# Two transformer blocks on one core: the order of the opening, four multiplications between the first block's layers, and one softmax step in the pooling

## The chip, the cores and the metric

One core of a Trainium2 chip runs the whole program. The metric is the device time of one execution in microseconds (us), lower is better; of several executions the median is given.

## What is computed

The reference runs two blocks one after the other on 256 positions of 1024 channels, all in fp32. The change touches only the first block. It has two layers, and each layer works on two streams of 256 positions, the latent `x` and the context `ctx` (512 columns together):

```python
sa, ca, ga, sm, cm, gm = ada_params(c_lat, w_ada[l], b_ada[l])   # silu(c) @ w_ada + b_ada, six parts
h  = modulate(rms_norm(x, g_mix[l]), sa, ca)                     # norm * (1 + scale) + shift
u, q, k, v = split_heads(h @ w_in[l])
...
mix = concat([pool_mixer(u, ...), head_out(o_att, ...)])
x = x + ga * (mix @ w_out[l])
x = x + gm * sq_relu_mlp(modulate(rms_norm(x, g_mlp[l]), sm, cm), w_mlp1[l], w_mlp2[l])
```

The first product of the program is therefore `h @ w_in[0]`. It needs the norm of the input, the shift and scale that come from the condition vector and eight chunks of `w_ada`, and the first chunks of `w_in`. The second block (two sequence mixers and two convolutional feed-forward parts) is not touched.

## The kernel before, in words

Activations lie transposed in on-chip memory, as 8 channel tiles of 128 channels by 512 columns. Each fp32 product is made of three products of shorter operands: weights and activations are split into a high part (ScalarE copies it out, `w_hi`, `h_hi`) and a rest (VectorE subtracts, `w_lo`, `h_lo`), and TensorE adds hi·hi, hi·lo and lo·hi.

The weights come as one stream of 190 chunks of 1 MB (1024 input channels by 256 output columns; `w_raw` has four slots, `w_hi` and `w_lo` two). SyncE issues the transfers in a fixed order, and from chunk 4 on it waits for a slot whose rest is made (`lo_ready`). A chunk is split in two parts of four channel tiles each (`split_hi` L1254, `split_lo` L1779), each with its own semaphore. The transfers of one queue are worked off in the order of issue.

Every engine's program is written out by hand, so an instruction that waits holds back all behind it on its engine. The order is that of the functions below.

**The opening.** SyncE (L368) issues the inputs, the vectors (332 KB), the constants (712 KB), the modulation chunks 0 and 1, the weight chunks 0 and 1, the modulation chunks 2 to 7, and the weight chunks 2 and 3. Modulation chunks go in pairs, one pair for a group of two channel tiles:

- `first_ada(n)` (PE, L838) multiplies chunk n with the condition vector, 8 short products. The two of a pair add up in one place; `first_row(group)` (DVE, L2045) copies the sums out, `first_columns(group)` (PE, L849) turns them into columns, and its namesake on DVE (L2050) adds the bias and makes the factor of two channel tiles.
- `first_raw(t)` (DVE, L2062) multiplies channel tile t with that factor and with the norm, which `norm_broadcast(0)` (PE, L681) has spread over the partitions; `first_hi(t)` (ACT, L1423) and `first_lo(t)` (DVE, L2071) make the two parts.
- `first_tile(k, n)` (PE, L859) is the product of channel tile k with weight chunk n, 6 products of 512 columns.
- `keep_busy` (PE, L877) is a run of products that nothing reads.

The order on TensorE around the first product is:

```python
            first_ada(0)
            norm_broadcast(0)
            first_ada(1)
            first_columns(0)
            keep_busy(3, 4)
            first_ada(2)
            pe.wait_ge(lam_exp, 1)
            first_tile(0, 0)
            first_tile(0, 1)
            first_ada(3)
```

**The pooling of the first layer.** `pooling` goes through 8 pieces m. TensorE makes two products a piece, ScalarE copies (`pool_y`, `h_hi`), VectorE makes the rest (`h_lo`, L1911). `between` names steps of the attention that stand between pieces: on VectorE `weights(0)` after piece 2 and `weights(1)` after piece 6. TensorE starts the third scores, `score(2)` (L736), only when the rest of all 8 pieces is made (`po_lo`).

**Between the layers of the first block.** `norm_gap(2, 10, 1, 1, 3)` (L690) sums the squares of the last channel tiles, multiplies four modulation chunks and spreads the norm; then `tile_pairs` (L550) multiplies each channel tile with two weight chunks as soon as the tile is there.

## Time and profile before

| | |
|---|---|
| three runs | 1599.64 us median (1599.47 to 1600.46) |
| the profiled execution | 1601.88 us |
| its span in the profile | 1600.0 us |
| TensorE busy | 1561.6 us, 98% |
| VectorE, ScalarE busy | 1097.9 us, 752.3 us |
| mean granted TensorE clock | 0.995 |

The span is the time from the first to the last record; the profiled execution took 1.88 us more than that. The granted clock is the share of full speed that TensorE was given; 1.00 is 2.4 GHz and 0.50 is 1.2 GHz.

### The profile page before, as it was taken

The numbers are of one execution on the slowest core, as the hardware profiler recorded it, in microseconds if no ns is written. First come the engines' busy times: TensorE is split into PE (matmuls) and PEld (weight loads), VectorE is DVE, ScalarE is ACT, GpSimd is POOL, SyncE is SP. The second block draws the span as 40 slices with busy tenths as digits, with TensorE's granted clock in tenths as the row PEclk, the third lists the DMA queues.
The fourth block names the chain that finished last, engine by engine and source line by source line (L and its number), as shares of the span: only waits on it lengthen the run. The fifth ranks groups of instructions, "written<-read, shape, count | busy, mean of one in ns | idle before, by whom it ended". The sixth has DMA issues, their size and how long they took to land.

```text
span 1600.0 us, 27587 instructions
## 1 busy us (share of the span) xinstructions
PE 1561.6 (98%) x11282; PEld 1418.5 (89%) x11282; DVE 1097.9 (69%) x1683; ACT 752.3 (47%) x1082; POOL 105.6 (7%) x106
## 2 busy tenths in 40 slices
PE   8999999999999999999999999999999998999998
PEld 5797687888888887978999999999999998999998
DVE  4844748555574755767665668658787889887786
ACT  4213734223231333265444455666564668665554
POOL 0100000000000000000000010201020200020110
PEclk9999999999999999999999999999999999999999
DMA  9752254333333333325544543235555544555551
GB/s 396 308 230 79 81 213 180 107 137 124 131 136 126 131 110 126 133 79 211 185 169 172 194 174 107 84 130 189 181 184 185 183 159 158 187 182 187 184 183 54
DMA packets 36239, 258.83 MB, mean 162 GB/s; under 512 B 4055, under 2 KB 4056, under 8 KB 5168
## 3 DMA queue, kind: packets, MB, share of 16 engines
q1 hardware_dynamic: 29664, 211.85, 37.0%
q0 software_dynamic: 6480, 45.63, 7.6%
q8 instruction: 70, 1.15, 0.3%
q14 instruction: 25, 0.20, 0.0%
HBM read 256.41 MB, written 1.05 MB: 161 GB/s over the span
## 4 chain that ended last, share of the span: by engine, by line
PE 87%; DVE 7%; ACT 3%; issue 2%; DMA 1%; SPq 0%; DVEq 0%; ACTq 0%
PE ps L502 16%; PE ps L504 16%; PE ps L503 16%; PE ps L538 4%; PE ps L540 4%; PE ps L539 4%; PE ps L610 2%; PE ps L611 2%; PE ps L612 2%; PE ps L626 1%; PE ps L519 1%; PE ps L521 1%; PE ps L520 1%; DMA ada_r<-in_w_ada 1%; DVE w_lo L1786 1%
## 5 line engine op out<-in xcount | busy, mean ns | idle before, releaser
L1265 ACT ACTIVATE w_hi<-w_raw 128x1024 fp32r<-128x1024 f32 x380 | 398.1, 1056 | 535.3 <-PE ps L504 272.7
L1786 DVE TENSOR_TENSOR w_lo<-w_raw,w_hi 128x1024 fp32r<-128x1024 f32 x380 | 467.1, 1233 | 167.8 <-ACT w_hi L1265 164.4
L502 PE MATMUL ps<-h_hi,w_hi 128*128 128x256 f32 (+1 forms) x1552 | 474.5, 306 | 5.2 <-issue 2.8
L504 PE MATMUL ps<-h_hi,w_lo 128*128 128x256 f32 (+1 forms) x1552 | 471.5, 304 | 0.0
L503 PE MATMUL ps<-h_lo,w_hi 128*128 128x256 f32 (+1 forms) x1552 | 471.5, 304 | 0.0
L502 PEld LDWEIGHTS ps<-h_hi,w_hi 128*128 128x128 f32 x1552 | 296.5, 191 | 21.0 <-issue 5.0
L504 PEld LDWEIGHTS ps<-h_hi,w_lo 128*128 128x128 f32 x1552 | 296.5, 191 | 12.1
L503 PEld LDWEIGHTS ps<-h_lo,w_hi 128*128 128x128 f32 x1552 | 296.6, 191 | 11.7
L538 PE MATMUL ps<-g_hi,w_hi 128*128 128x256 f32 (+1 forms) x448 | 140.4, 313 | 0.0
L539 PE MATMUL ps<-g_lo,w_hi 128*128 128x256 f32 (+1 forms) x448 | 140.4, 313 | 0.0
L540 PE MATMUL ps<-g_hi,w_lo 128*128 128x256 f32 (+1 forms) x448 | 140.4, 313 | 0.0
L2009 DVE SCALAR_TENSOR_TENSOR x<-ps,ada,x 128x256 f32<-128x256 f32 x120 | 50.9, 478 | 89.7 <-PE ps L540 60.3
L502 PE MATMUL ps<-g_hi,w_hi 128*128 128x256 f32 (+1 forms) x368 | 111.5, 303 | 0.0
L504 PE MATMUL ps<-g_hi,w_lo 128*128 128x256 f32 (+1 forms) x368 | 111.0, 302 | 0.0
L503 PE MATMUL ps<-g_lo,w_hi 128*128 128x256 f32 (+1 forms) x368 | 110.9, 301 | 0.0
L2480 DVE SCALAR_TENSOR_TENSOR conv_y<-ffn_s,vec,conv_y 128x255 f32<-128x255 f32 x192 | 95.7, 539 | 7.5 <-ACT conv_y L1666 5.7
L610 PE MATMUL ps<-w_hi,h_hi 128*128 128x256 f32 x320 | 92.1, 288 | 0.0
L611 PE MATMUL ps<-w_hi,h_lo 128*128 128x256 f32 x320 | 90.5, 283 | 0.0
L612 PE MATMUL ps<-w_lo,h_hi 128*128 128x256 f32 x320 | 90.5, 283 | 0.0
L540 PEld LDWEIGHTS ps<-g_hi,w_lo 128*128 128x128 f32 x448 | 85.5, 191 | 5.0
L538 PEld LDWEIGHTS ps<-g_hi,w_hi 128*128 128x128 f32 x448 | 85.5, 191 | 5.0
L539 PEld LDWEIGHTS ps<-g_lo,w_hi 128*128 128x128 f32 x448 | 85.5, 191 | 5.0
(375 smaller groups left out, 2510.5 us busy)
## 6 DMA issues: line engine op xcount, KB each, us to landing
w_raw<-in_w_stream SPq DMA_DIRECT2D x190, 1024.0 KB, 4.8
ada_r<-in_w_ada POOLq DMA_DIRECT2D x20, 1024.0 KB, 5.3
ada_g<-in_w_ada POOLq DMA_DIRECT2D x16, 1024.0 KB, 7.2
ada_r<-in_w_ada SPq DMA_DIRECT2D x4, 1024.0 KB, 15.9
ada_g<-in_w_ada SPq DMA_DIRECT2D x4, 1024.0 KB, 26.5
ada_s<-in_w_ada POOLq DMA_DIRECT2D x4, 1024.0 KB, 5.1
x<-in_x_in SPq DMA_DIRECT2D x2, 1024.0 KB, 6.0
pmat<-in_pool_mats POOLq DMA_DIRECT2D x2, 1024.0 KB, 7.5
```

Source lines behind the costliest of these rows:

```text
L502: mm(o, wh, hi[:, k, cols], start=(k == 0), stop=False)
L503: mm(o, wh, lo[:, k, cols], start=False, stop=False)
L504: last = mm(o, wl, hi[:, k, cols], start=False, stop=(k == KT - 1))
L538: mm(o, wh, hi[:, k, cols], start=(k == 0), stop=False)
L539: mm(o, wh, lo[:, k, cols], start=False, stop=False)
L540: last = mm(o, wl, hi[:, k, cols], start=False, stop=(k == KT - 1))
L610: mm(o, h_hi[:, k, t], w_hi[:, s, k, :], start=(k == 0), stop=False)
L611: mm(o, h_lo[:, k, t], w_hi[:, s, k, :], start=False, stop=False)
L612: last = mm(o, h_hi[:, k, t], w_lo[:, s, k, :], start=False, stop=(k == KT - 1))
L1265: A(w_hi[:, n % 2, k, :].rearrange("p k n -> p (k n)"), w_raw[:, n % 4, k.start * CH:k.stop * CH], ACT.Copy)\
L1786: TT(w_lo[:, n % 2, k, :].rearrange("p k n -> p (k n)"), w_raw[:, n % 4, k.start * CH:k.stop * CH], w_hi[:, n % 2, k, :].rearrange("p k n ...
L2480: last = STT(y, ffn_s[:, t, 0:SEQ - back], V(f"ffn{l}", o), y, ALU.mult, ALU.add)
```

## The change

- SyncE issues weight chunks 0 and 1 as halves: the halves for the first four channel tiles after modulation chunk 1 (semaphores `half_in`), the others after modulation chunk 5. ScalarE's `split_hi` waits for each part's own landing.
- TensorE multiplies modulation chunk 1 ahead of the norm's spread, and modulation chunk 2 behind both products of the first channel tile.
- ScalarE splits the first parts of both weight chunks ahead of the first channel tile, and the second parts behind the fourth. VectorE makes the second parts' rest behind the second group.
- At the end of `norm_gap` for norm 2, TensorE waits until all of the layer's results have been taken (`psum_free`) and makes four products of constants that nothing reads.
- In the first layer's pooling VectorE's `weights(1)` stands after piece 5.
- `lam_e` and `gg_ready` are dropped; their increments go to `lam_exp` and `lam_prod`, at higher counts.

```diff
--- before.py
+++ after.py
@@ -270,9 +270,10 @@
             sem("conv0"), sem("conv_done"), sem("gelu_ready"), sem("prod_ready"), sem("prod_hi"))
         xc0, xc_done, xc_hi, gate_act = (
             sem("xc0"), sem("xc_done"), sem("xc_hi"), sem("gate_act"))
-        gg_ready, mean2, rbc_copied = sem("gg_ready"), sem("mean2"), sem("rbc_copied")
-        lam_e, lam_c, sig_r, sig_i, rg_exp, rg_s, rg_sqrt, rg_y, rg_yhi, rg_ylo, rg_log = (
-            sem("lam_e"), sem("lam_c"), sem("sig_r"), sem("sig_i"), sem("rg_exp"), sem("rg_s"), sem("rg_sqrt"),
+        mean2, rbc_copied = sem("mean2"), sem("rbc_copied")
+        half_in = [sem(f"half_in{i}") for i in range(2)]
+        lam_c, sig_r, sig_i, rg_exp, rg_s, rg_sqrt, rg_y, rg_yhi, rg_ylo, rg_log = (
+            sem("lam_c"), sem("sig_r"), sem("sig_i"), sem("rg_exp"), sem("rg_s"), sem("rg_sqrt"),
             sem("rg_y"), sem("rg_yhi"), sem("rg_ylo"), sem("rg_log"))
         out_ready, stored = sem("out_ready"), sem("stored")
         xg_done = sem("xg_done")
@@ -373,9 +374,13 @@
             sp.dma_start(cst[:, :], cst_in).then_inc(cst_in_s, 16)
             for i in range(ADA_START):
                 sp.dma_start((ada_r + ada_g)[i][:, :], w_ada[i]).then_inc(ada_start_in[i], 16)
+                half = KT * CH // 2
                 if i == 1:
                     for r in range(2):
-                        sp.dma_start(w_raw[:, r, :], w_stream[r]).then_inc(raw_in[r], 16)
+                        sp.dma_start(w_raw[:, r, 0:half], w_stream[r][:, 0:half]).then_inc(half_in[r], 16)
+                if i == 5:
+                    for r in range(2):
+                        sp.dma_start(w_raw[:, r, half:], w_stream[r][:, half:]).then_inc(raw_in[r], 16)
             for r in range(2, 4):
                 sp.dma_start(w_raw[:, r, :], w_stream[r]).then_inc(raw_in[r], 16)
             for n in range(4, 8):
@@ -698,7 +703,11 @@
                     ada_chunk(i, group, (ada_r + ada_g)[i], ada_gap_in[i], 16 * (gap + 1))
                 if broadcast_at == ADA_GAP[gap]:
                     norm_broadcast(k)
-                if k != 2:
+                if k == 2:
+                    pe.wait_ge(psum_free, N_MLP[0] + 32)
+                    for _ in range(4):
+                        mm(ps[:, 2, 0:CH], ident, cst[:, 0:CH], start=True, stop=True)
+                else:
                     ada_columns(group, ADA_GAP[gap])
 
             def pooling(streams, m0, second):
@@ -886,14 +895,14 @@
             mm(ps[:, 0, 0:4], ones, small[:, S_LAMP:S_LAMP + 4], start=True, stop=True).then_inc(lam_sum, 1)
             pe.wait_ge(c_ready, 1)
             first_ada(0)
+            first_ada(1)
             norm_broadcast(0)
-            first_ada(1)
             first_columns(0)
             keep_busy(3, 4)
-            first_ada(2)
             pe.wait_ge(lam_exp, 1)
             first_tile(0, 0)
             first_tile(0, 1)
+            first_ada(2)
             first_ada(3)
             first_tile(1, 0)
             first_columns(1)
@@ -1257,7 +1266,9 @@
                     return
                 w = 16 * (n // 4 + 1)
                 for part in parts:
-                    if part == 0:
+                    if n < 2:
+                        act.wait_ge((half_in, raw_in)[part][n], 16)
+                    elif part == 0:
                         act.wait_ge(raw_in[n % 4], w if it is None else it * (per * 4) + w)
                     if n >= 2:
                         act.wait_ge((half_used, gemm_done)[part], at(n - 1))
@@ -1294,7 +1305,7 @@
             def raw_hi(k, j):
 
                 if k == 4 and j == 0:
-                    act.wait_ge(gg_ready, 1)
+                    act.wait_ge(lam_prod, 2)
                 for t in (2 * j, 2 * j + 1):
                     A(h_hi[:, t, 0:SEQ], x[:, t, 0:SEQ], ACT.Copy, scale=raw_gain(k, t)).then_inc(norm_hi, 1)
 
@@ -1417,9 +1428,9 @@
             norm_root(0)
             act.wait_ge(lam_sum, 1)
             A(sm(S_LE, 4), ps[:, 0, 0:4], ACT.Exp).then_inc(lam_exp, 1)
-            A(S2[:, 0:8], V("lam_od", 0, 8), ACT.Abs).then_inc(lam_e, 1)
-            act.wait_ge(lam_e, 1)
-            A(S2[:, 0:8], S2[:, 0:8], ACT.Exp, scale=-1.0).then_inc(lam_e, 1)
+            A(S2[:, 0:8], V("lam_od", 0, 8), ACT.Abs).then_inc(lam_exp, 1)
+            act.wait_ge(lam_exp, 2)
+            A(S2[:, 0:8], S2[:, 0:8], ACT.Exp, scale=-1.0).then_inc(lam_exp, 1)
             def first_hi(t):
                 act.wait_ge(norm_raw, t + 1)
                 for s in range(2):
@@ -1428,13 +1439,12 @@
                 last.then_inc(norm_hi, 1)
 
             split_hi(0, parts=(0,))
-            first_hi(0)
             split_hi(1, parts=(0,))
-            first_hi(1)
+            for t in range(4):
+                first_hi(t)
             split_hi(0, parts=(1,))
-            first_hi(2)
             split_hi(1, parts=(1,))
-            for t in range(3, KT):
+            for t in range(4, KT):
                 first_hi(t)
             for l in range(2):
                 if l:
@@ -1964,7 +1974,7 @@
                 split_lo(N_WOUT[l] + 1)
                 between = {2 - l: lambda: weights(0)}
                 if l == 0:
-                    between[6] = lambda: weights(1)
+                    between[5] = lambda: weights(1)
                 pooling(2 - l, 8 * l, l, between)
                 if l:
                     weights(1)
@@ -2038,7 +2048,7 @@
             for l in range(2):
                 last = TT(small[:, S_LAMP + 2 * l:S_LAMP + 2 * l + 2], V(f"lam{l}", 0, 2), V(f"lam{l}", 2, 2), ALU.mult)
             last.then_inc(lam_prod, 1)
-            TT(S2[:, S2_GG:S2_GG + KT], V("g_final", 0, KT), V("mix_g0", 0, KT), ALU.mult).then_inc(gg_ready, 1)
+            TT(S2[:, S2_GG:S2_GG + KT], V("g_final", 0, KT), V("mix_g0", 0, KT), ALU.mult).then_inc(lam_prod, 1)
             dve.wait_ge(cst_in_s, 16)
             norm_diagonal(0)
 
@@ -2086,7 +2096,6 @@
             first_raw(1)
             first_lo(1)
             first_row(1)
-            split_lo(0, parts=(1,))
             for group in range(1, 4):
                 first_columns(group)
                 first_raw(2 * group)
@@ -2096,6 +2105,7 @@
                 if group < 3:
                     first_row(group + 1)
                 if group == 1:
+                    split_lo(0, parts=(1,))
                     split_lo(1, parts=(1,))
 
             def lambdas():
@@ -2105,7 +2115,7 @@
                     own.step(TS(sm(S_GS + l), V(f"g_sub{l}"), 1.0 - LAM_INIT[l], None, ALU.mult))
                     own.join()
                     own.step(TS(sm(S_NLAM + l), sm(S_NLAM + l), -LAM_INIT[l], None, ALU.add))
-                dve.wait_ge(lam_e, 2)
+                dve.wait_ge(lam_exp, 3)
                 e_, s_, q_, p_ = S2[:, 0:8], S2[:, 24:32], S2[:, 32:40], S2[:, 40:48]
 
                 def then(ins):
```

TensorE at the opening, from the first modulation chunk to the fourth. `ada_r_68` to `ada_r_71` are modulation chunks 0 to 3, `diag,cst` is the norm's spread, `cst,rows` the columns, `diag` alone `keep_busy`, `h_hi,w_hi` the start of the first channel tile. Before:

```order
L845 MATMUL ps<-ada_r_68,c_win 32x256 x8
L684 MATMUL ps<-diag,cst 128x512
L845 MATMUL ps<-ada_r_69,c_win 32x256 x8
L855 MATMUL ps<-cst,rows 128x4 x2
L879 MATMUL ps<-diag 128x256 x3
L845 MATMUL ps<-ada_r_70,c_win 32x256 x8
L869 MATMUL ps<-h_hi,w_hi 128x512
...
L845 MATMUL ps<-ada_r_71,c_win 32x256 x8
```

Now:

```order
L854 MATMUL ps<-ada_r_68,c_win 32x256 x8
L854 MATMUL ps<-ada_r_69,c_win 32x256 x8
L689 MATMUL ps<-diag,cst 128x512
L864 MATMUL ps<-cst,rows 128x4 x2
L888 MATMUL ps<-diag 128x256 x3
L878 MATMUL ps<-h_hi,w_hi 128x512
...
L854 MATMUL ps<-ada_r_70,c_win 32x256 x8
L854 MATMUL ps<-ada_r_71,c_win 32x256 x8
```

Chunk 1 stands ahead of the spread, and chunk 2 behind the first tile's products, next to chunk 3.

VectorE at the opening, from the second channel tile's rest on (`h_lo`). `w_lo<-w_raw,w_hi` is the rest of half a weight chunk, `rows<-ps` a pair's sums, `ada` and `mod` what follows from the columns. Before:

```order
L2075 SCALAR_TENSOR_TENSOR h_lo<-h_raw,ada,h_hi 128x256 x2
L2048 COPY rows<-ps 128x256
L1786 TENSOR_TENSOR w_lo<-w_raw,w_hi 128x1024
L2055 TENSOR_TENSOR ada<-ps,vec 128x2x2 x2
L2059 SCALAR_TENSOR_TENSOR mod<-ada,vec 128x4
L2068 SCALAR_TENSOR_TENSOR h_raw<-x,mod,ps 128x256 x4
L2075 SCALAR_TENSOR_TENSOR h_lo<-h_raw,ada,h_hi 128x256 x4
L2048 COPY rows<-ps 128x256
L1786 TENSOR_TENSOR w_lo<-w_raw,w_hi 128x1024
L2055 TENSOR_TENSOR ada<-ps,vec 128x2x2 x2
```

Now:

```order
L2085 SCALAR_TENSOR_TENSOR h_lo<-h_raw,ada,h_hi 128x256 x2
L2058 COPY rows<-ps 128x256
L2065 TENSOR_TENSOR ada<-ps,vec 128x2x2 x2
L2069 SCALAR_TENSOR_TENSOR mod<-ada,vec 128x4
L2078 SCALAR_TENSOR_TENSOR h_raw<-x,mod,ps 128x256 x4
L2085 SCALAR_TENSOR_TENSOR h_lo<-h_raw,ada,h_hi 128x256 x4
L2058 COPY rows<-ps 128x256
L1796 TENSOR_TENSOR w_lo<-w_raw,w_hi 128x1024 x2
L2065 TENSOR_TENSOR ada<-ps,vec 128x2x2 x2
```

Both weight rests stand behind the sums of the third pair and ahead of that group's columns; before, one stood ahead of the second group and one there.

TensorE between the layers, from the last short sums to the first product of the second layer (`cst` alone is the new products). Before:

```order
L676 MATMUL ps<-cst,sq 128x1 x4
L626 MATMUL ps<-ada_r_69,c_win 32x256 x8
L626 MATMUL ps<-ada_r_70,c_win 32x256 x8
L684 MATMUL ps<-diag,cst 128x512
L626 MATMUL ps<-ada_r_71,c_win 32x256 x8
L565 MATMUL ps<-h_hi,w_hi 128x512
```

Now:

```order
L681 MATMUL ps<-cst,sq 128x1 x4
L631 MATMUL ps<-ada_r_69,c_win 32x256 x8
L631 MATMUL ps<-ada_r_70,c_win 32x256 x8
L689 MATMUL ps<-diag,cst 128x512
L631 MATMUL ps<-ada_r_71,c_win 32x256 x8
L709 MATMUL ps<-cst 128x256 x4
L570 MATMUL ps<-h_hi,w_hi 128x512
```

The four products stand between the last modulation chunk and the first channel tile; nothing else moved.

## Rows read from the trace of the kernel before

**Rows 1.** The page, busy time by engine: us (share of the span), instructions.

```profile
PE 1561.6 (98%) x11282; PEld 1418.5 (89%) x11282; DVE 1097.9 (69%) x1683; ACT 752.3 (47%) x1082; POOL 105.6 (7%) x106
```

**Rows 2.** TensorE's timeline of the opening: start, us, line, tiles [idle before <-releaser].

```profile
15.41 1.13 PE L684 MATMUL ps<-diag,cst 128*128 128x512 f32 x2
16.47 1.07 PE L845 MATMUL ps<-ada_r,c_win 128*32 128x256 f32 x16
18.09 0.61 PE L855 MATMUL ps<-cst,rows 128*128 128x4 f32 x4 [0.55 <-DVE rows L2048]
18.56 1.54 PE L879 MATMUL ps<-diag 128*128 128x256 f32 x6
24.77 1.94 PE L845 MATMUL ps<-ada_r,c_win 128*32 128x256 f32 x16 [4.67 <-DMA ada_r<-in_w_ada]
...
39.74 0.61 PE L855 MATMUL ps<-cst,rows 128*128 128x4 f32 x4 [0.42 <-DVE rows L2048]
...
46.36 0.50 PE L869 MATMUL ps<-h_hi,w_hi 128*128 128x512 f32 x1
```

**Rows 3.** The chain that ended last, its longest piece in the opening: start, us.

```profile
5.08 19.55 DMA ada_r<-in_w_ada
```

**Rows 4.** Opening by stretches: length, busy time by engine, granted clock, DMA share, GB/s.

```profile
18.00:20.10 2.10, 2.01 (x10) 1.50 (x10) 1.25 (x7) 1.06 (x1) 0.00 (x0) 1.00 1.01 421
20.10:24.70 4.60, 0.00 (x0) 0.00 (x0) 3.98 (x7) 2.44 (x5) 0.00 (x0) 0.89 1.01 417
24.70:27.00 2.30, 2.23 (x17) 1.06 (x18) 0.88 (x2) 1.27 (x2) 0.00 (x0) 0.50 1.02 424
...
30.40:32.00 1.60, 1.60 (x17) 0.94 (x19) 0.00 (x0) 0.00 (x0) 0.00 (x0) 0.97 1.03 430
```

**Rows 5.** TensorE's timeline between the two layers of the first block.

```profile
614.61 1.07 PE L626 MATMUL ps<-ada_r,c_win 128*32 128x256 f32 x16
617.80 0.80 PE L565 MATMUL ps<-h_hi,w_hi 128*128 128x512 f32 x1 [2.12 <-DVE h_lo L1839]
```

**Rows 6.** The stretch that holds the wait and what follows.

```profile
615.00:625.00 10.00, 7.88 (x42) 5.99 (x31) 9.73 (x25) 5.45 (x12) 0.00 (x0) 0.83 0.31 107
```

**Rows 7.** VectorE's timeline at the end of the first layer's pooling.

```profile
153.54 0.48 DVE L1911 SCALAR_TENSOR_TENSOR h_lo<-ps,vec,h_hi 128x256 fp32r<-128x256 f32 x1 [0.81 <-ACT h_hi L1344]
...
154.39 0.75 DVE L1938 SCALAR_TENSOR_TENSOR wgt<-prob,small 128x512 f32<-128x512 f32 x1
155.06 0.48 DVE L1911 SCALAR_TENSOR_TENSOR h_lo<-ps,vec,h_hi 128x256 fp32r<-128x256 f32 x1
```

**Rows 8.** TensorE's timeline at the same place.

```profile
155.59 1.99 PE L736 MATMUL ps<-kT,qT 64*128 64x512 f32 x8 [1.42 <-DVE h_lo L1911]
```

**Rows 9.** ScalarE's timeline of the opening.

```profile
18.35 1.06 ACT L1265 ACTIVATE w_hi<-w_raw 128x1024 fp32r<-128x1024 f32 x1 [2.17 <-DMA w_raw<-in_w_stream]
```

**Rows 10.** DMA rate over 0 to 80 us, in 40 slices.

```profile
GB/s 45 283 418 400 434 438 426 418 426 418 426 414 418 430 414 434 406 438 410 422 430 311 262 25 266 422 410 442 295 8 143 418 414 442 156 94 426 360 430 406
```

**Rows 11.** VectorE's timeline of the opening.

```profile
19.28 0.87 DVE L2068 SCALAR_TENSOR_TENSOR h_raw<-x,mod,ps 128x256 f32<-128x256 f32 x2
20.07 1.22 DVE L1786 TENSOR_TENSOR w_lo<-w_raw,w_hi 128x1024 fp32r<-128x1024 f32 x1
21.20 0.88 DVE L2075 SCALAR_TENSOR_TENSOR h_lo<-h_raw,ada,h_hi 128x256 fp32r<-128x256 f32 x2
...
41.20 1.66 DVE L2068 SCALAR_TENSOR_TENSOR h_raw<-x,mod,ps 128x256 f32<-128x256 f32 x4
```

**Rows 12.** TensorE's waits over the span: us in total, times, longest.

```profile
PE ps L1008 <- ACT a_pT L1528: 2.4, 2, 2.2
...
PE ps L1131 <- issue: 2.1, 1, 2.1
```

**Rows 13.** The stretches that hold the two long waits of rows 12.

```profile
1000.00:1050.00 50.00, 47.64 (x424) 45.50 (x419) 29.91 (x42) 34.16 (x66) 10.94 (x8) 1.00 0.29 106
1050.00:1100.00 50.00, 47.95 (x388) 47.30 (x388) 34.05 (x55) 30.31 (x52) 0.00 (x0) 0.97 0.41 142
```

## The prediction

> **What bounds the kernel.** The busy times come first: TensorE works in 1561.6 of 1600.0 us [rows 1], so a change can win only where it stands still or runs slowly, or by shortening its work. The change removes no work. I looked at TensorE's timeline at the three places that the change touches.
>
> *Opening.* After three filler products that end at 20.10 us TensorE waits 4.67 us, until modulation chunk 2 lands [rows 2]. The chain that ended last runs through that transfer, issued at 5.08 and landed at 24.63 [rows 3]. The granted clock falls in that wait and stands at 0.50 afterwards; it is back within 0.1 us of 30.4 [rows 4]. Later TensorE waits another 0.42 for a pair's sums [rows 2].
>
> *Between the layers.* The last modulation chunk ends at 615.68, and the first channel tile starts at 617.80, after 2.12 us [rows 5]. Here too the clock falls [rows 6].
>
> *Pooling.* TensorE waits 1.42 us for the rest of piece 8 before the third scores [rows 8]; on VectorE a softmax step stands between the rests of pieces 7 and 8 [rows 7].
>
> **The change part by part.**
>
> *Start of the first tile.* Weight chunk 0 lands at 18.35, where ScalarE's wait for it ends [rows 9]. The queue moves about 425 GB/s throughout, also while the 332 and 712 KB transfers pass [rows 10]; 1024 KB are 1.05 MB, so one takes 2.47 us. Modulation chunk 1, one transfer ahead, then lands at 15.88, the first half of chunk 0 at 17.1, that of chunk 1 at 18.35. So chunk 1's products, now first, run from 15.9 to 16.95, the norm's spread starts at 16.85, and the columns follow 1.06 us behind, as in the timeline before (16.47 less 15.41), at 17.9. They started at 18.09 [rows 2]. This move alone gives 0.19 us; between nothing (if the chunk lands at 16.1) and 0.55, the whole wait removed, I take 0.19. ScalarE splits both first halves by 19.45; before, the first channel tile's copy started about 20.2, so nothing is late. VectorE's order up to the first tile's rest is unchanged, so the rest, which ended at 22.08 [rows 11], now ends at 21.9. TensorE's first tile starts at 21.95 where chunk 2 started at 24.77: 2.8 us gained. The wait shrinks to about 2.0 us (fillers 18.4 to 19.9).
>
> *From there to the fifth channel tile.* Before, from 24.77 to 46.36 [rows 2], TensorE did eight tile products, six modulation chunks and two column steps in 21.6 us. Of these, 0.42 was the wait for sums, and 5.7 (24.77 to 30.5) ran at half speed, which costs half of that, 2.85. The same work at full speed is 18.3 us. The columns of the third group will find their sums earlier, since both chunks of a pair now stand ahead of a whole tile product; that 0.42 goes.
>
> If the clock holds, the fifth tile starts at 21.95 + 18.3 = 40.3, which is 6.1 us early. If it falls once at the new wait and comes back as it did between the layers, 3.4 us run at half speed and 1.7 are lost: 4.4 us gained.
>
> *What is late next.* Modulation chunks 2 to 5 land at 22.2, 24.6, 27.1 and 29.6, each ahead of its use in either case. The second halves land at 30.8 and 32.0 (as many bytes are ahead of the last as were ahead of chunk 5's end: 24.63 + 3 x 2.47). Then VectorE is the cover: two rests of 1.22 [rows 11] from 33.0 to 35.3, half a microsecond of columns, 1.66 for two tiles times the norm, some 0.2 for ScalarE's copy, and 0.88 for the rest [rows 11] put the fifth tile's operands at 38.5, before 40.3. The spare is 1.8 us. With all later steps in the old order, TensorE is then the bound up to the pooling, and the gain is handed on. GpSimd issues the next modulation chunks once the first eight are used, so 4 to 6 us earlier, and they share the queue with weight chunks 3 to 5: 2.8 + 2.1 MB at 425 GB/s are 11.5 us at most, from 40.3 to 51.8, and the first is wanted near 52. That just fits.
>
> *SyncE.* Two more issues of 0.5 us, far ahead of the landings: nothing.
>
> *Between the layers.* Three filler products took 1.54 us [rows 2], so four take 2.05: from 615.6 to 617.65, inside the wait that ends at 617.80. Their semaphore was reached before the norm could be made, so it adds no wait. The granted clock of 0.83 over 10 us is 3.4 us at half speed [rows 6], worth 1.7. The bounds are nothing (the clock falls anyway) and 1.7; as it stands at 1.00 in the stretch to 20.10 that the three fillers close [rows 4], I take 1.7.
>
> *Pooling.* The step took from the end of piece 7's rest (about 153.95) to 155.06 [rows 7]: 1.1 us. Put behind piece 6's rest, it fills 0.81 of waiting [rows 7]; piece 8's rest then follows the copy by ScalarE and ends near 154.8 instead of 155.54. TensorE gains 0.7 us of its 1.42 [rows 8]. The bounds are nothing and 1.1.
>
> *The shared semaphores* change no order: nothing.
>
> **The sum.** With the fall of the clock at the new wait: 4.4 + 1.7 + 0.7 = 6.8 us. Against the profiled execution, 1601.88, that is 1595.1. The median of the runs shown lies 2.24 below it, so I predict 1592.8.
>
> **The rivals.**
>
> *The clock falls in the short wait (forecast).* Two of three waits of such length were followed by half speed: 2.12 us between the layers, and the 2.1 us before L1131, whose stretch shows 0.97. The third, 2.2 us before L1008, was not: its stretch has 1.00 [rows 12, 13]. Chance 0.45: 1592.8.
>
> *It holds.* The wait is a little shorter than all three, and dense products follow. That is 8.5 us: 1591.1. Chance 0.32.
>
> *The halves cost more than their bytes.* Chunk 0 landed at 18.35 and modulation chunk 2 at 24.63, 6.28 us for two transfers that need 4.94; 1.34 us are unaccounted for. If each of the four halves brings such a pause, modulation chunk 7 lands 5.4 us later than 37.0 and the fifth tile starts at 43.3, 3.0 us behind 40.3: 1594.1, with a held clock. Against it: the rate in [rows 10] has no dip at the small transfers. Chance 0.10. The Trainium skill, "DMA: Bandwidth & Descriptors", section "Anatomy of one DMA", speaks against the change here: each transfer costs some 2.0 us besides its bytes, so two more cost 4 us; paid in series, that would make it 1592.8 with a held clock. No row shows such a cost for transfers that are queued one behind the other.
>
> *The four products don't hold the clock*, or are too short: 1.7 us less gained than in either of the first two cases, 1592.8 to 1594.5. Chance 0.08.
>
> *The second halves come far too late (slower).* They now stand behind six modulation chunks, and VectorE's wait for them is ahead of the third group's columns, so everything from the fifth tile on hangs on it. With the last half landed at time L, the fifth tile can start at L + 5.5 (copy 1.06, rest 1.22, then the 3.2 above). Slower than before needs a start behind 46.36 + 2.4 = 48.8, so L past 43.3, 11 us behind my 32.0. At 2.47 us a transfer, some four or five transfers would have to get ahead. Price: 0.5 to 3 us over 1599.6. Chance 0.02. The remaining 0.03 is left to what I haven't seen.
>
> **Range and chances.** From 1589.6 (clock held, and the later fall of [rows 13] gone too: 3% of 50 us is 3 us at half speed, 1.5 lost) to 1595.6 (fall, no hold between the layers, some waiting on transfers). The measurement tells 0.2%, 3.2 us, from no change, so "faster" is below 1596.4: the first four cases almost whole, 0.91; the same 0.06; slower 0.03.
>
> **What would show it.** Right: TensorE's first 512-column product near 22.0, no wait on a modulation chunk behind it, the fifth tile between 40.3 and 42.0, clock 1.00 from 615 to 625, the third scores 0.7 us earlier relative to the pooling. Wrong: TensorE waits before the fifth tile on VectorE's rest or on a landing; the second halves land behind 35; a wait for the window's first modulation chunks near 52; or the clock still falls between the layers.

## The result, and the profile after

| | before | changed |
|---|---|---|
| median of 12 executions | 1599.38 us | 1596.54 us |
| lowest, highest | 1598.01, 1600.68 | 1595.18, 1599.32 |
| ratio | | 0.9982, 95% interval 0.9975 to 0.9989 |
| profiled execution, its span | 1601.88, 1600.0 | 1597.92, 1596.1 |
| TensorE busy | 1561.6 | 1562.7 |

The change gains 2.8 us where 6.8 were forecast, and 1596.54 lies outside the range of 1589.6 to 1595.6. Yet the lines of the changed kernel look almost as the prediction drew them. TensorE's timeline of the opening (start, us, line, tiles, idle before):

```profile
13.87 1.07 PE L854 MATMUL ps<-ada_r,c_win 128*32 128x256 f32 x16
15.80 1.07 PE L854 MATMUL ps<-ada_r,c_win 128*32 128x256 f32 x16 [0.86 <-DMA ada_r<-in_w_ada]
16.80 1.13 PE L689 MATMUL ps<-diag,cst 128*128 128x512 f32 x2
17.77 0.50 PE L864 MATMUL ps<-cst,rows 128*128 128x4 f32 x4
18.13 1.54 PE L888 MATMUL ps<-diag 128*128 128x256 f32 x6
21.75 0.47 PE L878 MATMUL ps<-h_hi,w_hi 128*128 128x512 f32 x1 [2.08 <-DVE h_lo L2085]
...
41.38 0.50 PE L878 MATMUL ps<-h_hi,w_hi 128*128 128x512 f32 x1
...
52.99 1.29 PE L631 MATMUL ps<-ada_g,c_win 128*32 128x256 f32 x20
```

Against [rows 2]: the wait of 4.67 for modulation chunk 2 is now one of 2.08 for the first tile's rest, the 0.42 is gone, and the fifth tile starts at 41.38 instead of 46.36. After 21.75 TensorE waits for nothing up to 60 us. ScalarE and VectorE show why the halves cost nothing. ScalarE:

```profile
17.30 1.06 ACT L1276 ACTIVATE w_hi<-w_raw 128x1024 fp32r<-128x1024 f32 x1 [1.46 <-DMA w_raw<-in_w_stream]
18.59 1.06 ACT L1276 ACTIVATE w_hi<-w_raw 128x1024 fp32r<-128x1024 f32 x1 [0.23 <-DMA w_raw<-in_w_stream]
...
33.13 1.04 ACT L1276 ACTIVATE w_hi<-w_raw 128x1024 fp32r<-128x1024 f32 x1
```

VectorE:

```profile
34.39 2.35 DVE L1796 TENSOR_TENSOR w_lo<-w_raw,w_hi 128x1024 fp32r<-128x1024 f32 x2
```

The two first halves land 1.29 us apart. Half a chunk is 0.52 MB, 1.23 us at the 425 GB/s of [rows 10]. The second halves are there when ScalarE comes to them (no idle time ahead of 33.13).

TensorE between the layers, against [rows 5]:

```profile
603.94 1.07 PE L631 MATMUL ps<-ada_r,c_win 128*32 128x256 f32 x16
604.94 1.05 PE L681 MATMUL ps<-cst,sq 128*128 128x1 f32 x8
605.93 3.62 PE L631 MATMUL ps<-ada_r,c_win 128*32 128x256 f32 x32
609.48 1.12 PE L689 MATMUL ps<-diag,cst 128*128 128x512 f32 x2
610.53 1.07 PE L631 MATMUL ps<-ada_r,c_win 128*32 128x256 f32 x16
611.53 1.99 PE L709 MATMUL ps<-cst 128*128 128x256 f32 x8
613.72 0.50 PE L570 MATMUL ps<-h_hi,w_hi 128*128 128x512 f32 x1 [0.19 <-DVE h_lo L1849]
```

The four products take 1.99 us and leave 0.19 of the wait of 2.12. But two modulation chunks ahead of them took 3.62, and 1.94 in other traces. The stretches (length, busy PE, PEld, DVE, ACT, POOL, granted clock, DMA share, GB/s) show what happened here and at three other places:

```profile
21.70:25.90 4.20, 4.15 (x11) 3.30 (x12) 2.74 (x5) 0.91 (x2) 0.00 (x0) 0.59 1.02 431
...
605.00:610.00 5.00, 5.00 (x44) 2.66 (x42) 2.27 (x5) 1.21 (x2) 0.00 (x0) 0.66 0.57 203
...
613.70:625.00 11.30, 11.28 (x51) 9.38 (x52) 10.93 (x28) 6.43 (x14) 0.00 (x0) 1.00 0.00 0
940.00:945.00 5.00, 5.00 (x32) 3.95 (x32) 4.08 (x10) 1.16 (x2) 0.00 (x0) 0.66 0.49 169
1020.00:1028.00 8.00, 7.27 (x47) 6.52 (x47) 4.80 (x9) 4.39 (x12) 0.00 (x0) 0.79 0.35 131
```

The clock is 1.00 after the four products (613.7 to 625), where it fell before [rows 6], but it has already fallen ahead of them, with no idle time in between. A share of 0.34 off in 5 us is 3.4 us at the lower level of 1.2 GHz. I call such a stretch a fall; nearly all of them last 3.41 us. The pooling against [rows 8]:

```profile
149.83 1.99 PE L745 MATMUL ps<-kT,qT 64*128 64x512 f32 x8 [0.65 <-DVE h_lo L1921]
```

The wait of 1.42 is 0.65 now. So where did four of the 6.8 us go? Two theories stood at this point. One: the changed kernel pays somewhere behind for what it gained in the opening. The other: the first trace of before was not a usual execution, and my sum started from it.

### The profile page after: what moved, and what is told of

It is laid out like the page before. It is cut to its first block, busy times and chain, and to the rows that moved or that the text cites. A ratio compares the mean times of both kernels' runs of the same rounds, so it can differ in the third digit from the quotient of the medians.

```text
span 1596.1 us, 27605 instructions
## 1 busy us (share of the span) xinstructions
PE 1562.7 (98%) x11290; PEld 1419.4 (89%) x11290; DVE 1097.4 (69%) x1683; ACT 752.6 (47%) x1082; POOL 105.7 (7%) x106
## 4 chain that ended last, share of the span: by engine, by line
PE 87%; DVE 7%; ACT 3%; issue 1%; DMA 1%; SPq 0%; DVEq 0%; ACTq 0%
PE ps L507 16%; PE ps L509 16%; PE ps L508 16%; PE ps L543 4%; PE ps L544 4%; PE ps L545 4%; PE ps L615 2%; PE ps L616 2%; PE ps L617 2%; PE ps L631 2%; PE ps L524 1%; PE ps L526 1%; PE ps L525 1%; DVE w_lo L1796 1%; DVE small L1931 1%
```

## The experiments

The runs came in three groups: r_before, e1_open, e2_gap and e3_pool; r_after, e4_nogap, e5_fill and e7_whole; e9_spread, e11_waits, e5_again and r2_before. The kernel before ran beside each group on the same chip, 23 to 29 executions, and each ratio is to it.

**The kernel before again (r_before, then r2_before), unchanged.**

> The kernel before, unchanged, for a second trace of it. Theory A (the path gains of the change are real, about 5 us in the opening and 0.8 in the pooling, and what is missing was lost to half-speed stretches at other places): the opening of this trace is as in the first one, the first tile's products start near 26.6 us and the fifth tile near 46.4, and the granted clock falls at other places than 617.6 and 1057.9 or at the same ones by chance. Theory B (the first trace of before was unusually late in its opening): modulation chunk 2 lands 1 us or more before 24.6, the fifth tile starts 1 to 3 us before 46.4, and the usual gain of the opening is only 2 to 3 us.

> The kernel before, a third trace. If the first trace of before was late in its opening by chance, this one has the wait ahead of chunk 2's products at 3.2 to 3.7 us (4.67 there), one fall of 3.4 us in the opening (6.83 there) and the first window chunk at 55.4 to 55.8 us (57.97 there). If the first trace was the usual one, it shows 4.6 us and 57.9 again.

One time each: 1598.33 and 1599.77. TensorE's timeline of r2_before:

```profile
18.82 1.54 PE L879 MATMUL ps<-diag 128*128 128x256 f32 x6
23.39 1.19 PE L845 MATMUL ps<-ada_r,c_win 128*32 128x256 f32 x16 [3.02 <-DMA ada_r<-in_w_ada]
...
55.52 0.64 PE L626 MATMUL ps<-ada_g,c_win 128*32 128x256 f32 x8
...
153.13 1.13 PE L736 MATMUL ps<-kT,qT 64*128 64x512 f32 x4 [1.42 <-DVE h_lo L1911]
...
615.39 0.50 PE L565 MATMUL ps<-h_hi,w_hi 128*128 128x512 f32 x1 [2.12 <-DVE h_lo L1839]
...
1591.84 0.59 PE L684 MATMUL ps<-diag,cst 128*128 128x256 f32 x2
```

The first trace of before at the same place of the main loop:

```profile
57.97 1.29 PE L626 MATMUL ps<-ada_g,c_win 128*32 128x256 f32 x20
```

The stretch from 23 to 31 us, in the first trace and in r2_before:

```profile
23.00:31.00 8.00, 6.23 (x27) 4.20 (x28) 1.96 (x5) 1.85 (x3) 0.00 (x0) 0.57 1.01 420
23.00:31.00 8.00, 7.61 (x49) 5.08 (x50) 3.19 (x7) 1.85 (x3) 0.00 (x0) 0.79 1.01 418
```

The wait for modulation chunk 2 is 3.02 here, 3.22 in r_before, 3.58 and 3.17 in the two kernels below that keep the old opening (e2_gap, e3_pool), and 4.67 in the first trace [rows 2]. The first modulation chunk of the main loop starts at 55.52, 55.62, 55.36 and 55.66, and at 57.97 in the first trace. That execution's opening was 2.3 to 2.6 us late: some 1.3 by a later landing and the rest by a fall twice as long behind it (6.8 us at the lower level instead of 3.4). The second theory holds. What delayed the landing stays open. Weight chunk 0 was in at 18.30 to 18.46 in the four other traces and at 18.35 in this one, and from 15 to 23.3 us the transfers ran at 420 GB/s here and at 420 to 423 there.

This trace also allows a clean subtraction, since it and the first trace of the change have falls at the same places (24 or 22, 940, 1022 to 1024), but for one more in the change at 606. From 55.52 to 52.99 the change is 2.53 us ahead, at the third scores 3.30 (153.13 to 149.83), and at the last spread of a norm 1.69 (1591.84 to 1590.15 in the row below, of the change). The steps save 3.3 us, and one more fall takes 1.6 of them.

```profile
1590.15 0.60 PE L689 MATMUL ps<-diag,cst 128*128 128x256 f32 x2
```

**The opening alone (e1_open).** Before, with SyncE's, TensorE's, ScalarE's and VectorE's edits of the opening and the merged semaphores; the fence shows two of the places.

```diff
+                        sp.dma_start(w_raw[:, r, 0:half], w_stream[r][:, 0:half]).then_inc(half_in[r], 16)
...
+            first_ada(1)
             norm_broadcast(0)
```

> The opening part of the change alone (halves, the order of the first chunks on TensorE, ScalarE and VectorE). Theory A: 4 to 5 us faster than before in the median; fifth tile at 41 to 42 us. Theory B: 2 to 3 us faster.

1597.36 us, 0.9985 (0.9974 to 0.9996): 2.3 us. Its trace has the fall elsewhere, in the new wait for chunk 1:

```profile
13.95 1.07 PE L850 MATMUL ps<-ada_r,c_win 128*32 128x256 f32 x16
15.88 1.93 PE L850 MATMUL ps<-ada_r,c_win 128*32 128x256 f32 x16 [0.86 <-DMA ada_r<-in_w_ada]
17.74 1.73 PE L689 MATMUL ps<-diag,cst 128*128 128x512 f32 x2
...
23.29 0.47 PE L874 MATMUL ps<-h_hi,w_hi 128*128 128x512 f32 x1 [2.08 <-DVE h_lo L2081]
```

Chunk 1's products take 1.93 us instead of 1.07, and the first tile starts 1.5 us later. The main loop's first modulation chunk starts at 53.0 all the same, as where the fall comes behind the first tile. One fall costs about as much at either place; without any it starts at 51.5 (e4_nogap). The 2.3 us fit theory B; the interval reaches from 0.6 to 4.2 us.

**The four products alone (e2_gap).**

```diff
+                if k == 2:
+                    pe.wait_ge(psum_free, N_MLP[0] + 32)
+                    for _ in range(4):
+                        mm(ps[:, 2, 0:CH], ident, cst[:, 0:CH], start=True, stop=True)
```

> The four products of constants between the layers alone. Theory A: they cover only their own wait; the clock still falls in some executions at the short sums ahead of them, so 0 to 1 us faster in the median, and in the trace the 2 us wait before the first channel tile is gone. If they hold the clock always (the forecast's step): 1.5 to 1.7 us faster.

1599.61 us, 1.0001 (0.9992 to 1.0009). The wait went from 2.12 to 0.19 and nothing was gained: the interval leaves room for 1.3 us at most, and 1.7 is outside.

**The softmax step alone (e3_pool).**

```diff
-                    between[6] = lambda: weights(1)
+                    between[5] = lambda: weights(1)
```

> The softmax step moved ahead by one piece, alone. Both theories: the wait before the third scores falls from 1.4 to 0.6 us, 0.7 to 0.8 us faster. If instead the attention behind it is bound by another chain, 0 to 0.3 us faster.

1599.49 us, 1.0005 (0.9996 to 1.0015). In its trace the third scores start at 152.50, in r_before's at 153.24, with openings alike (55.66 and 55.62); the 0.77 less of waiting is there. The times don't show it: the interval leaves room for 0.6 us at most, less than the 0.7 to 0.8 expected. The spans further down tell why.

**The change again (r_after).**

> The changed kernel again, unchanged. The opening is now taken to be worth 2.5 us (the second trace of before had its first tiles 2.3 us earlier than the first) and the pooling 0.8: 3.3 us faster than before in the median, 2.5 to 4. The clock falls in this trace at 3 to 5 places, not all the same as in its first trace. If the rest is lost in a fixed place of the program, the falls are the same ones: 22.3, 606.0, 940.5 and 1022.4 us.

1595.14 us, 0.9967 (0.9954 to 0.998), from six executions: 4.7 us, after 2.8 in the first measurement and above the 2.5 to 4 expected. Its trace has two falls, not three to five, at 16.3 and 1019.8; of the first trace's four places only the last comes again, so the rest is not lost in a fixed place. There is none between the layers:

```profile
610.00:625.00 15.00, 14.80 (x70) 11.98 (x67) 14.33 (x35) 9.24 (x18) 0.00 (x0) 1.00 0.19 70
```

**The change without the four products (e4_nogap).**

```diff
-                if k == 2:
-                    pe.wait_ge(psum_free, N_MLP[0] + 32)
-                    for _ in range(4):
-                        mm(ps[:, 2, 0:CH], ident, cst[:, 0:CH], start=True, stop=True)
-                else:
+                if k != 2:
```

> The change without the four products between the layers. If they are worth nothing on average, as their trial alone said (1.0001): equal to the changed kernel within 0.5 us, with the 2.1 us wait back ahead of the first channel tile. If they hold the clock in the changed kernel (forecast): 1.7 us slower than it.

1596.51 us, 0.998 (0.9972 to 0.9989). The wait of 2.12 is back, and in this trace so is a fall, at 612.05. Neither branch is met: beside r_after, on the same chip, it is 1.4 us slower (12 executions from 1594.92 to 1599.85, against six from 1593.47 to 1596.16), which speaks for the products; to its kernel before it stands between the two measurements of the change, 0.9982 and 0.9967, and the products alone measured 1.0001. Those two measurements of one kernel lie 1.9 us apart, more than the 1.4.

**The weight chunks whole (e7_whole).** The order of the change, but chunks 0 and 1 in one transfer each, behind modulation chunk 1.

```diff
-                        sp.dma_start(w_raw[:, r, 0:half], w_stream[r][:, 0:half]).then_inc(half_in[r], 16)
+                        sp.dma_start(w_raw[:, r, :], w_stream[r]).then_inc(raw_in[r], 16)
```

> The change with weight chunks 0 and 1 landed whole behind modulation chunk 1, as before; the orders on TensorE, ScalarE and VectorE as changed. If the order alone carries the gain (chunk 2 is now used behind the first tile, so its landing near 23.3 is early enough): fifth tile within 0.5 us of the changed kernel's 41.4, time equal. If the halves carry it: modulation chunks 2 to 5 land 2.5 us later, TensorE waits for them, and it is 1.5 to 2.5 us slower than the changed kernel.

1598.96 us, 0.9997 (0.9988 to 1.0006): the gain is gone. TensorE:

```profile
23.82 0.47 PE L874 MATMUL ps<-h_hi,w_hi 128*128 128x512 f32 x1 [3.95 <-DVE h_lo L2081]
```

ScalarE, where the first channel tile stands behind both chunks' first parts:

```profile
18.47 1.06 ACT L1272 ACTIVATE w_hi<-w_raw 128x1024 fp32r<-128x1024 f32 x1 [2.43 <-DMA w_raw<-in_w_stream]
20.95 1.06 ACT L1272 ACTIVATE w_hi<-w_raw 128x1024 fp32r<-128x1024 f32 x1 [1.43 <-DMA w_raw<-in_w_stream]
21.91 0.89 ACT L1434 ACTIVATE h_hi<-h_raw,ada 128x256 fp32r<-128x256 f32 x2
```

In this order ScalarE waits for the whole of chunk 1, and the first tile starts 2.1 us later than with halves. TensorE does not wait for a later modulation chunk, as the second branch had it; the fifth tile starts at 43.45 instead of 41.38 for the first tile's lateness alone. So the new order needs the halves; alone it would bring some half a microsecond (the main loop's modulation chunk at 55.06 against 55.5). Not tested are whole chunks with ScalarE's old order, where the first channel tile's copy stands ahead of chunk 1's split; how much of the gain that would keep is open.

**The old order of chunk 1 and the spread (e9_spread).** The rest as in the change.

```diff
             first_ada(0)
-            first_ada(1)
             norm_broadcast(0)
+            first_ada(1)
             first_columns(0)
```

> The change with the old order of ada(0), the norm's spread, ada(1); halves, four products and softmax step stay. My theory: moving chunk 1 ahead of the spread brings nothing, since ada(0) ends at 15.8 us and chunk 1 lands only 0.9 us later, so TensorE waits 0.86 us for it and the columns' product is no earlier (17.77). Without the move the spread runs in that wait: first tile at 21.6 to 21.9 us when no fall of the clock comes ahead of it, no fall near 16 us, ratio to the kernel before as the change's, 0.997 to 0.998, and within 0.5 us of the change. Rival: the move is what makes the opening short; then the first tile comes 1 us or more later (22.8 or more) and half of the opening's 2.5 us goes, ratio 0.9985 or more.

1595.56 us, 0.9978 (0.9967 to 0.9989), the change's own. TensorE:

```profile
13.91 1.07 PE L854 MATMUL ps<-ada_r,c_win 128*32 128x256 f32 x16
15.12 1.13 PE L689 MATMUL ps<-diag,cst 128*128 128x512 f32 x2
16.18 1.07 PE L854 MATMUL ps<-ada_r,c_win 128*32 128x256 f32 x16
17.80 0.61 PE L864 MATMUL ps<-cst,rows 128*128 128x4 f32 x4 [0.55 <-DVE rows L2058]
...
21.89 0.47 PE L878 MATMUL ps<-h_hi,w_hi 128*128 128x512 f32 x1 [2.08 <-DVE h_lo L2085]
```

The columns start 3.89 us behind chunk 0 in this order and 3.90 in the change. The move trades a wait of 0.55 for the sums for one of 0.86 for the landing. The change itself did not run in this group, so the two are compared by their ratios and by the traces.

**Six filler products instead of three (e5_fill, e5_again).**

```diff
-            keep_busy(3, 4)
+            keep_busy(6, 4)
```

> The change with six filler products instead of three ahead of the first tile, so that TensorE waits 0.5 us there instead of 2.1. Theory: the fall of the clock at 22.3 us is due to that wait, and costs 1.7 us; here the clock stays at 1.00 there and the fifth tile starts 1.7 us earlier, at about 39.7; 1 to 1.7 us faster than the changed kernel. Rival: the clock falls anyway for the weak products ahead (one-column sums, 32-column chunks) and fillers at half speed run past the end of the wait: 0 to 1 us slower than it.

> The change with six steps of filler products in place of three, a second time, as the partner of the two others. First time 0.9965 [0.9952, 0.9979]. If the six steps keep the clock in the opening, this is again 0.9960 to 0.9970 with the first tile at 21.7 us and the window chunk at 51.5; if that was chance, the change's own 0.9967 to 0.9982 with a first tile at 23.4 us or a fall behind it.

1594.18 us, 0.9965 (0.9952 to 0.9979), and the second time 1597.23 us, 0.9982 (0.9971 to 0.9992). Both traces have the first tile at its early place (21.74 and 21.90, wait 0.78), no fall in the opening and the main loop's chunk at 51.5 and 51.6. The opening did what was expected both times, though e4_nogap and e9_spread have no fall there with three fillers either, so the traces don't prove that the fillers keep it away. The two times differ by 3 us nevertheless, and the second misses the 0.9960 to 0.9970 expected. The second trace has falls at 604 and 1051, the first only one at 1050.

**Four more products in each of the two long waits of the second block (e11_waits).** On top of the six: ahead of the wait at 1017 us for ScalarE's `a_pT`, and ahead of the one at 1050 that [rows 12] lists as L1131.

```diff
+                    if u == 0:
+                        for _ in range(4):
+                            mm(ps[:, 4, 0:CH], ident, cst[:, 0:CH], start=True, stop=True)
...
+            for _ in range(4):
+                mm(ps[:, 7, 0:CH], ident, cst[:, 0:CH], start=True, stop=True)
```

> The change with six steps of filler products in the opening, and with four filler products ahead of each of the two waits of about 2.1 us near 1020 and 1050 us. Theory: the half-speed stretches of 3.41 us at 1020 and at 1050 to 1058 us follow those waits; with products in them no such stretch remains but the tail's, each one gone is worth 1.7 us: 1592.5, 1.7 us below the kernel with the six fillers alone in the same call, span about 1589.8. Rival A: the stretches come at places that no wait sets and only move (to 606 or 940 us); then the span is that of the six fillers, 1591.5, and the time equal within 0.5 us. Rival B: the added products delay the real ones behind them, by up to 0.2 us each: 0.4 us slower.

1595.75 us, 0.9977 (0.9966 to 0.9987). Its trace: waits of 0.42 and 0.32 are left, and the clock holds behind both (1.00), but falls at 604.6 and 939.2:

```profile
600.00:625.00 25.00, 24.81 (x160) 17.94 (x160) 18.98 (x46) 11.22 (x22) 0.53 (x1) 0.93 0.24 85
930.00:960.00 30.00, 27.56 (x227) 24.93 (x227) 20.86 (x34) 18.08 (x28) 4.66 (x5) 0.94 0.43 144
1010.00:1035.00 25.00, 24.41 (x198) 23.01 (x197) 16.14 (x24) 19.55 (x38) 1.02 (x2) 1.00 0.18 60
1040.00:1070.00 30.00, 28.85 (x233) 27.38 (x232) 16.00 (x26) 19.06 (x34) 0.00 (x0) 1.00 0.23 74
```

The two waits brought no fall, as my theory has it, and there are falls at other places, as rival A has it. The time doesn't decide between them: it is 1.5 us under e5_again and 1.6 over e5_fill, the same kernel; the spans below tell more. Rival B's delay is not there, since both waits still have idle time left.

**What spreads the times.** The spans of the timed executions are not spread evenly; they stand on steps 1.1 to 1.6 us apart:

| kernel | executions | spans, and how many |
|---|---|---|
| before (three groups) | 81 | 1594.6 to 1594.7 (5), 1596.0 to 1596.4 (23), 1597.3 to 1598.0 (19), 1598.4 to 1599.1 (24), above (10) |
| changed (both) | 18 | 1591.7 (1), 1592.8 to 1593.6 (8), 1594.5 to 1594.8 (4), 1596.0 to 1596.3 (5) |
| e11_waits | 12 | 1590.7 to 1590.8 (2), 1592.3 to 1592.4 (3), 1593.9 to 1594.0 (2), 1595.4 to 1595.6 (5) |

The traces tell what a step is. This is where the granted clock falls in each (the last fall, behind the last long run of products, is left out):

| trace | span | falls at |
|---|---|---|
| before, first | 1600.0 | 23.7 (6.83 us long), 618, 1058 |
| r_before | 1596.5 | 24, 1055 |
| r2_before | 1597.8 | 24, 942, 1024 |
| e2_gap | 1595.9 | 23, 1054 |
| e3_pool | 1597.1 | 24, 615, 1055 |
| e1_open | 1598.6 | 16, 606 (6.83 us long), 616, 1057 |
| e7_whole | 1595.1 | 25, 1022 |
| changed, first | 1596.1 | 22, 606, 940, 1022 |
| r_after | 1593.2 | 16, 1020 |
| e9_spread | 1591.6 | 1018 |
| e4_nogap | 1594.5 | 612, 940, 1052 |
| e5_fill | 1591.5 | 1050 |
| e5_again | 1593.2 | 604, 1051 |
| e11_waits | 1593.9 | 605, 939 |

In the seven traces of kernels with the halves, the new order on ScalarE and VectorE and the softmax step, one fall gives 1591.5 and 1591.6, two 1593.2 to 1593.9, three 1594.5, four 1596.1. So a step is one fall. The same kernel lands on different steps in different executions, and step for step the change is 2.6 to 3.2 us ahead of before. In the first measurement its median execution (span 1594.8) and that of before (about 1597.7) both stand on the third step; in r_after its median (1593.0) stands on the second, which is why that measurement shows 4.7 us. Two of the 12 executions of e11_waits, at 1590.7, must have had no fall: their mean granted clock is 0.999, where one fall gives 0.998 and two 0.997.

The steps also tell more of two trials that the times left open. Nine of the 12 spans of e3_pool stand at 1595.6, 1596.8 to 1597.2 and 1598.1 to 1598.3, some 0.6 to 0.7 us below a step of before, and none of before's 81 lies at those places: the softmax step's gain is there, and more falls hid it. And e11_waits stands 0.7 to 0.9 us below the six fillers alone, whose 18 spans lie at 1591.3 to 1591.5, 1593.1 to 1593.4, 1594.6 to 1594.7 and 1596.2 to 1596.5. The 13 other traces have exactly one fall at 1018 to 1024 or at 1050 to 1058; e11_waits has none at either place. So, as far as one trace and these spans show, the products in those two waits take one fall away, worth about 0.8 us and not 1.7, and the falls at 604 and 939 are places that kernels without these products have too (604 in e5_again, 940 in three others).

## Why the prediction was wrong

*The failed step is the last of the sum: "The median of the runs shown lies 2.24 below it, so I predict 1592.8."* The three terms were sized in an execution that was late in just the opening that I took apart, and 2.24 was then the very lateness that the median does not have. The same microseconds were subtracted twice, once as gain of the opening and once as distance to the median. Its span of 1600.0 is longer than 74 of 81 of the same kernel, the usual opening ends 2.4 us earlier, and the change shortens that one by 2.5. So the opening's term of 4.4 was worth 2.5 against the median. Without the 2.24 the sum gives 1595.1; without the 1.7 for the held clock too, the second term that failed, 1596.8. With the terms as measured, 2.5 + 0.8 + nothing to 1.3 for the products, and the median 1599.4, the sum would have been 1594.8 to 1596.1 against 1596.54. The clue was in the trace, and I had it in hand: "1.34 us are unaccounted for" between chunk 0 and modulation chunk 2. I read it as a price that transfers might always pay; it was the mark of one late landing, as chunk 0 landed at the usual time and chunk 2's products started 1.2 to 1.4 us earlier in the four other traces.

*Start of the first tile.* Landings at 15.80, 17.30 and 18.59, forecast 15.88, 17.1 and 18.35; the tile at 21.75, forecast 21.95. Right, but for the 0.19 that I gave to chunk 1 ahead of the spread: by the traces of e9_spread and the change that is worth 0.0.

*To the fifth tile.* Forecast 42.0 with one fall, measured 41.38. What the forecast named as late next was not late: the two rests ran at 34.39 and not 33.0 to 35.3, and TensorE still did not wait. The 4.4 us were near against that trace (5.0 measured) and mis-sized against the kernel: 2.5.

*Between the layers.* The four products took 1.99 for 2.05, and 0.19 of the wait was left, as forecast. The 1.7 us for the held clock was the mis-sized term: alone the products measured 1.0001, with 1.3 us as the most that the interval allows. Its ground was weak: the clock of 1.00 in the stretch that the three fillers close [rows 4] says what it was during them, and in the same trace it fell 3.6 us after their end. Two reasons are in the traces. The fall at this place is not in every execution: without the products, at 612, 615, 616 and 618 in four of six traces (in one of them, e1_open, behind one at 606), none in r_before and r2_before. And it can come earlier, at 604 to 606, in the one-column sums and modulation chunks ahead of the products, where no engine waits; that was so in three of eight traces with them. No fall began at 612 to 618 in those eight. Whether the products lower the number of falls per execution stays open: r_after beside e4_nogap says they do, e2_gap says they don't, and 14 traces don't tell.

*Pooling.* 0.77 measured in traces, 0.7 forecast; in the spans of e3_pool 0.6 to 0.7.

*The halves cost more than their bytes:* no. The two landings are 1.29 us apart for 1.23 us of bytes. The Trainium skill, "DMA: Bandwidth & Descriptors", section "Anatomy of one DMA", has some 2.0 us besides the bytes of each transfer, for those that GpSimd issues; the prediction left that condition out, and these are SyncE's. In series that would put the second half 3.2 us behind the first, as an estimate from that page. The trace shows 1.29, so whatever a transfer pays lies beside its neighbours' bytes here.

*The second halves too late:* no wait for them.

*The clock.* Of five traces with the new opening and three fillers, one (the change's first) has the forecast's fall behind the new wait; two (r_after and e1_open) have it at 16, in or behind the wait of 0.86 for chunk 1 that the change itself made and the forecast had no fall for, at about the same price; e4_nogap and e9_spread (with the old order of chunk 1) have the rival's held clock. That a fall came at the forecast's price in three of the five was in part luck, since the forecast knew of one of the two places. But I took falls for properties of places, and gave each its chance once. The runs show a handful of places where one can come, of which two to four are taken in a typical execution. The forecast of 1592.8 is a span of about 1591.0, below the shortest of 18 executions of the change (1591.7).

## What to carry to other kernels

Before a gain is read off a trace, compare the profiled execution with the median at the very place where the gain is to come from; if it stands above the median, the excess may sit in the term that you are about to count, and it must not be subtracted again. Filler products in a wait prove themselves only in times, not in the row of the wait: here the wait went from 2.12 to 0.19 and the time stood still. Where single executions differ by steps of a microsecond, compare step with step: that showed gains of 0.6 and 0.8 us which the medians hid. Halves of a transfer are worth having where only its first part is wanted early: in this order of ScalarE, whole chunks lost 2.1 of the opening's 2.5 us.

## What the runs showed of the hardware

- TensorE's clock falls from 2.4 to 1.2 GHz for 3.41 us at places that differ between executions of the same program: in the opening, and near 605 to 618, 940, 1020 and 1050. The Trainium skill, "TensorE: Matmul & The Clock Gate", section "Part 1: The HAM clock gate", tells of the point at which the clock rises in sustained work that it varies from run to run. The traces here show the like of the falls, with one at 16, at 22 or at none of the opening's places for the same code.
- A fall needs no long idle time ahead of it. Ahead of the one at 606 TensorE was busy throughout, with 16 one-column sums, a modulation chunk and 8 more such sums in the 3.8 us before; the one at 15.6 in e1_open began inside a wait of 0.86 us.
- A fall costs 1.5 to 1.6 us where TensorE sets the pace (the fifth tile starts at 41.38 with one and at 39.92 without in e4_nogap; 1.6 in the subtraction above), and less where another engine is close behind. Ahead of the fall of 1051 e5_again is 1.57 us ahead of e11_waits (the same product at 1050.45 and 1052.02), at the end 0.76 (1585.46 and 1586.22), so that fall cost 0.8.
- The landing of one transfer in the opening can be 1.3 us later in one execution than in four others, with the same order of issue and the same rate of the transfers.
